# Weight-ring slots moved apart by lines of 16 bytes, and rows of h given a stride of 2064 bytes

**Profile.** The page is one execution under the profiler, slowest core; times in us unless marked ns, Lnnn a source line. Parts: engine busy times, 40 slices in busy tenths (PEclk is TensorE's granted clock), DMA queues, the critical chain, the costliest instruction groups (busy, mean ns, idle before and its releaser), DMA issues.

```text
span 959.6 us, 13592 instructions
## 1 busy us (share of the span) xinstructions
PE 949.9 (99%) x5054; PEld 803.8 (84%) x5054; DVE 713.6 (74%) x1271; ACT 522.6 (54%) x892; POOL 23.1 (2%) x34
## 2 busy tenths in 40 slices
PE   9999999999999999999999999999999999999996
PEld 7888888888888888888887888888888888888885
DVE  7585766678756777777699887887988969875553
ACT  7564445456536665666556456555655645564442
POOL 0020000000011110000000000000000000000000
PEclk9999999999999999999999999999999999999999
DMA  8853743466557775556545656564556585655552
GB/s 341 345 177 132 269 168 130 175 215 230 180 172 220 220 220 187 187 187 235 172 173 178 217 199 202 179 244 169 194 194 216 190 321 208 222 185 176 176 175 88
DMA packets 57073, 193.51 MB, mean 202 GB/s; under 512 B 6448, under 2 KB 9392, under 8 KB 56368
## 3 DMA queue, kind: packets, MB, share of 16 engines
q1 hardware_dynamic: 54128, 188.71, 55.5%
q0 software_dynamic: 2304, 3.15, 1.9%
q10 hardware_dynamic: 576, 0.79, 0.2%
HBM read 187.38 MB, written 2.10 MB: 197 GB/s over the span
## 4 chain that ended last, share of the span: by engine, by line
PE 96%; DVE 1%; issue 1%; DMA 1%; ACT 0%; SPq 0%; POOLq 0%; POOL 0%; DVEq 0%; ACTq 0%
PE bank L1277 24%; PE bank L1287 13%; PE bank L1257 9%; PE bank L1258 9%; PE bank L1259 9%; PE bank L1328 8%; PE bank L1326 8%; PE bank L1327 8%; PE bank L1226 2%; PE bank L1376 2%; PE bank L1396 2%; PE bank L1267 2%; DMA raw<-in_w_s_dram 1%; DVE w_lo L764 0%; PE bank L1515 0%
## 5 line engine op out<-in xcount | busy, mean ns | idle before, releaser
L764 DVE TENSOR_TENSOR w_lo<-raw,w_hi 128x1024 fp32r<-128x1024 f32 (+2 forms) x326 | 372.9, 1173 | 78.8 <-ACT w_hi L540 77.0
L540 ACT ACTIVATE w_hi<-raw 128x1024 fp32r<-128x1024 f32 (+2 forms) x326 | 324.9, 1019 | 145.4 <-PE bank L1259 78.7
L1277 PE MATMUL bank<-hT,w_hi 128*128 128x512 f32 x976 | 236.8, 392 | 0.0
L1277 PEld LDWEIGHTS bank<-hT,w_hi 128*128 128x128 f32 x976 | 178.4, 188 | 35.0 <-DVE big L864 0.5
L1287 PE MATMUL bank<-hT,w_lo 128*128 128x256 f32 x976 | 132.1, 284 | 0.0
L1287 PEld LDWEIGHTS bank<-hT,w_lo 128*128 128x128 f32 x976 | 126.4, 191 | 6.4 <-issue 0.2
L1328 PE MATMUL bank<-w_hi,hT 128*128 128x512 f32 x284 | 110.8, 390 | 0.0
L1327 PE MATMUL bank<-w_lo,hT 128*128 128x512 f32 x284 | 110.6, 389 | 0.0
L1326 PE MATMUL bank<-w_hi,hT 128*128 128x512 f32 x284 | 110.6, 389 | 0.0
L1257 PE MATMUL bank<-w_hi,ybuf 128*128 128x512 f32 x264 | 103.8, 393 | 0.0
L1258 PE MATMUL bank<-w_lo,ybuf 128*128 128x512 f32 x264 | 102.9, 390 | 0.0
(11 more groups left out here) (184 smaller groups left out, 1020.2 us busy)
## 6 DMA issues: line engine op xcount, KB each, us to landing
raw<-in_w_s_dram SPq DMA_DIRECT2D x314, 512.0 KB, 4.3
bias_t<-in_bias_dram SPq DMA_DIRECT2D x24, 384.0 KB, 3.2
bias_t<-chosen POOLq DMA_DIRECT2D x16, 192.0 KB, 5.8
raw<-in_w_s_dram SPq DMA_DIRECT2D x6, 456.0 KB, 7.8
merged<-in_x_dram SPq DMA_DIRECT2D x2, 1024.0 KB, 12.4
raw<-in_w_s_dram SPq DMA_DIRECT2D x8, 256.0 KB, 3.3
big<-in_x_dram SPq DMA_DIRECT2D x1, 2048.0 KB, 10.5
big<-in_x_t_dram SPq DMA_DIRECT2D x7, 256.0 KB, 7.1
```

Source lines behind the costliest of these rows:

```text
L540: nc.scalar.activation(halves(g)[0], source(g), ACT.Copy).then_inc(hi_ready, 1)
L764: nc.vector.tensor_tensor(low, source(g), high.bitcast(F32), ALU.subtract).then_inc(lo_ready, 1)
L1277: ins = mm(bank[base(c) + n][:, :], wh[:, e, n * P:(n + 1) * P], hl_t[:, n_kt * j + e, :, :], start=j == 0 and e == 0, stop=last and e == ...
```

**Timings so far.**

| what | before |
|---|---|
| median of 3 runs | 961.0 us (960.85 to 961.37) |
| span of the profiled execution | 959.6 us |
| TensorE busy | 949.9 us (99%) |
| VectorE, ScalarE busy | 713.6 us (74%), 522.6 us (54%) |
| chain that ended last | PE 96%, DVE 1%, issue 1%, DMA 1% |
| TensorE waiting for another engine, all waits | 1.8 us |
| granted TensorE clock | 1.00 in every stretch up to 900 us, 0.97 after it |
| mean of a 512-column matmul, line 1259 on `ybuf` | 389 ns (x200) |
| mean of a 512-column matmul, line 1257 on `ybuf` | 393 ns (x264) |
| mean of a 256-column matmul, line 1287 on `hT` | 284 ns (x976) |

**Reference program.**

```python
h = _rmsnorm(x, ln_g)
(qa, ka, va, za, qb, ckv, iq, ik, iw, zb, qc, kc, vc, zc, ga, gb, gc) = _split_cols(h @ w_in)
ya = _mixer_a(qa, ka, va, sink, t5_bias) * silu(za)      # windowed attention
yb = _mixer_b(qb, rmsnorm(ckv), iq, ik, iw, w_uk, w_uv, t5_bias) * silu(zb)   # top-64 sparse attention
yc = _mixer_c(qc, kc, vc, c_rel_bias) * silu(zc)         # chunked attention
merged = sigmoid(ga) * (ya @ w_pa) + sigmoid(gb) * (yb @ w_pb) + sigmoid(gc) * (yc @ w_pc)
out = _rmsnorm(x + merged @ w_o, final_g)
```

**Modification.** Each slot of the rings gets a start of its own, a few lines of 16 bytes behind the multiple of 4096 bytes: 0, 1, 4 and 16 lines in `w_hi`, and 2, 3, 8 and 24 lines in `w_lo`. The rows of `hT` get 16 bytes behind their 2048. The tiles allotted behind these three move by 896 bytes in all. No instruction is added or taken away; only addresses differ.

```diff
+LINE = 4
+HI_AT = [1024 * i + LINE * n for i, n in enumerate((0, 1, 4, 16))]
+LO_AT = [1024 * i + LINE * n for i, n in enumerate((2, 3, 8, 24))]
...
-        w_hi = sb("w_hi", [P, RING, 1024], F32R)
-        w_lo = sb("w_lo", [P, RING, 1024], F32R)
-        hT = sb("hT", [P, KT, 2, SEQ], F32R)
+        w_hi = sb("w_hi", [P, RING * 1024 + LINE * 16], F32R)
+        w_lo = sb("w_lo", [P, RING * 1024 + LINE * 24], F32R)
+        hT_t = sb("hT", [P, KT, 2 * SEQ + LINE], F32R)
...
+        hT = hT_t[:, :, 0:2 * SEQ].rearrange("p k (a s) -> p k a s", a=2)
         h_hi, h_lo = hT[:, :, 0, :], hT[:, :, 1, :]
...
-            return [w[:, g % RING, 0:width(g)] for w in (w_hi, w_lo)]
+            return [w[:, at[g % RING]:at[g % RING] + width(g)] for w, at in ((w_hi, HI_AT), (w_lo, LO_AT))]
...
-                nc.scalar.activation(w_hi[:, g, 0:KW], raw[:, g, 0:KW], ACT.Copy).then_inc(hi_half, 1)
+                nc.scalar.activation(halves(g)[0][:, 0:KW], raw[:, g, 0:KW], ACT.Copy).then_inc(hi_half, 1)
```

More of the change, by code:

```diff
@@ L661, in _ @@
                 sc.wait_ge(raw_half[g], 16)
-                nc.scalar.activation(w_hi[:, g, 0:KW], raw[:, g, 0:KW], ACT.Copy).then_inc(hi_half, 1)
+                nc.scalar.activation(halves(g)[0][:, 0:KW], raw[:, g, 0:KW], ACT.Copy).then_inc(hi_half, 1)
                 sc.wait_ge(raw_in[g], 16)
-                nc.scalar.activation(w_hi[:, g, KW:2 * KW], raw[:, g, KW:2 * KW], ACT.Copy).then_inc(hi_ready, 1)
+                nc.scalar.activation(halves(g)[0][:, KW:2 * KW], raw[:, g, KW:2 * KW], ACT.Copy).then_inc(hi_ready, 1)
             for c, (kind, b, u) in enumerate(CHUNKS):
@@ L1047, in _ @@
                 ve.wait_ge(hi_half, g + 1)
-                nc.vector.tensor_tensor(w_lo[:, g, 0:KW], raw[:, g, 0:KW], w_hi[:, g, 0:KW].bitcast(F32),
+                nc.vector.tensor_tensor(halves(g)[1][:, 0:KW], raw[:, g, 0:KW], halves(g)[0][:, 0:KW].bitcast(F32),
                                         ALU.subtract).then_inc(lo_half, 1)
@@ L1052, in _ @@
                 ve.wait_ge(hi_ready, g + 1)
-                nc.vector.tensor_tensor(w_lo[:, g, KW:2 * KW], raw[:, g, KW:2 * KW],
-                                        w_hi[:, g, KW:2 * KW].bitcast(F32), ALU.subtract).then_inc(lo_ready, 1)
+                nc.vector.tensor_tensor(halves(g)[1][:, KW:2 * KW], raw[:, g, KW:2 * KW],
+                                        halves(g)[0][:, KW:2 * KW].bitcast(F32), ALU.subtract).then_inc(lo_ready, 1)
                 if g == 0:
```

**After the run.** The kernel now needs 0.95% more time.

| | before | after |
|---|---|---|
| median | 961.2 us (960.85 to 961.37) | 970.3 us (969.89 to 970.61) |
| ratio, after to before | | 1.0095, 95% interval 1.0081 to 1.0108 |
| span of the profiled execution | 959.6 us | 968.8 us |
| TensorE busy | 949.9 us | 959.6 us |
| TensorE waiting for another engine | 1.8 us | 1.4 us |

The account below looks back on a forecast made before the run. The prediction took TensorE to bound the kernel, counted up to 5.8 us of excess over 389 ns (2.9 + 1.8 + 1.1), and expected about half back: 961.0 - 3.0 = 958.0 us, between 953.5 and 961.5 us.

Parts of the forecast that it names:

- TensorE sets the time: Whole kernel: TensorE is busy 949.9 of 959.6 us; the change counts only if it reaches TensorE, through each matmul's length.
- the excess over 389 ns: 512-column matmuls slower than the best 389 ns, on sums, y and line 1277; taken as the most better placement returns.
- the 5.8 us counted: Most that could be gained: 2.9 us on line 1277, 1.8 us with the sums, 1.1 us on line 1257 with y.
- The step that failed: Most 512-column matmuls: already at 389 ns with slots a power of two apart, so nothing general was expected to be gained.
- new bad relations: Rings, h and tiles behind: moved relations may turn bad while old ones end, so about half the excess was expected back.
- The way named to the other side: Lines 1277 and 1287: odd 16-byte starts cost 3 ns per matmul, 5.9 us, ending near 967 us; slower by over 0.2%: 0.10.

**Why the prediction was wrong.**

It said 958.0 us, faster by 3.0; the kernel takes 970.3 us, slower by 9.1.

The main cause: the change took from TensorE's operands the common start that they had. Before, weights, h and y all start 128 bytes past a multiple of 512 in a partition, and a matmul of 512 columns on them takes 389 to 393 ns; after, nearly every pair starts differently, many off a multiple of 32 bytes, and the same matmuls take 392 to 398 ns. That is shown from both sides, for the operands taken together. With slots spread in lines of 512 bytes, which keep the common start, the kernel took 961.3 us, as before; with slots spread in the change's lines of 16 bytes, and h and y as before, 969.2 us. With only the tiles moved, by multiples of 128 bytes, so that they differ, it took 974.1 us. And with all operands at one start, sums included, 959.2 us (192 bytes past a multiple of 512) and 959.3 us (256 past it). The place of the common start counts too: with all operands moved on by the same 16 bytes, the kernel took 970.2 us.

Point by point:

- That TensorE sets the time, and the change acts through how long a matmul takes, was right. TensorE's busy time grew by 9.7 us, its waits stayed under 2 us, VectorE's and ScalarE's instructions took the same time.
- That the excess over 389 ns comes from placement was right for the products of the sums. They were slow (394 to 398 ns) because the sums start at 256 while the weights start at 128; with both at 256 they took 389 to 390 ns, and the change itself brought 392 to 395 ns, about 0.6 us less in all ((3 + 0 + 5) ns x 80). For the rest of the excess it was wrong: with all operands at 256 the wide matmuls of q, k and z still took 392 ns and the first line on y 393 ns, so 4.0 of the 5.8 us counted (2.9 + 1.1) could not be had by giving the operands one start.
- The step that failed: "The quiet matmuls, most of them, already run at 389 ns with slots a power of two apart, so nothing general is waiting there". The sum counted only what could be gained, up to 5.8 us, and put what the quiet matmuls (those at 389 ns) had to lose at nothing; it named new bad relations, but without a price. The gates' products of h, quiet before at 389 to 390 ns, take 394 ns after. There are over 3,000 matmuls of 512 columns, and most were quick because their operands shared a start. The slow sums, read together with the addresses, were the hint: the one operand that starts elsewhere was the one that was slow, so moving all others elsewhere should have been expected to slow them too.
- The way named to the other side, 3 ns more on each of the wide and narrow matmuls of q, k and z and 967 us, had the right sign and, for the wide ones, the right size (392 to 395 ns, 2.9 us). It was wrong on the narrow ones of 256 columns (284 to 283 ns), and left out the products where a ring moves. There the gates on h took 5, 5 and 4 ns more, x 284 = 4.0 us, and y 5 x 264 + 4 x 264 + 3 x 200 = 3.0 us more. That its 967 us lies near the 970.3 us measured is in part luck.
- Its mechanism, rows of h that start at single lines of 16 bytes, is one part of the cause. With the ring's slots alone in such lines, and rows of h as before, the kernel already took 969.2 us, 7.8 us of the loss. All operands 16 bytes later, none moved against another, took 970.2 us. But tiles moved only by 256, 640 and 896 bytes, all at multiples of 128, took 974.1 us. Each of the last two alone costs about as much as the change or more, and the two do not add up.

The sum of all groups by their mean durations comes to some 11 us, above the 9.1 measured; ends of matmuls are modelled, so the distance between starts (0.227 to 0.230 us in the products of y) is the safer size.

What stays open: the stride of h was not run alone; where between 16 and 64 bytes the step lies was not tried; and why 16 bytes cost at all is not shown. Nor is there a rule for a single pair of operands. In the run with the ring's slots alone in lines of 16 bytes, weights 256 bytes past h's start cost the wide matmuls of q, k and z nothing (229.4 ns between starts, 230.3 before). In the run with the tiles moved by multiples of 128, products of the sums with the high ring took 394 to 396 ns although both operands stood at 128. What is shown is that operands that all share one start are quick at 128 (all but the sums), 192 and 256 bytes past a multiple of 512.

**What to carry to other kernels.**

Where TensorE is busy throughout, look at the starts of its operands before moving anything: give the moving and the stationary tiles the same start within 512 bytes, at a multiple of 64 (128, 192 and 256 were quick here), and check any padding or new tile ahead of them for what it does to the tiles behind. Where one group of matmuls of the same shape is some nanoseconds slower than its likes, compare the places of its operands with theirs; moving one tile may bring it level. And when the slow minority is explained by a property, ask what the quick majority owes to it.

**What the runs showed of the hardware.**

- A float32 matmul of 512 columns with a new weight block each time starts every 0.226 to 0.227 us at full clock (granted clock 1.00) in the kernel before, where its operands share a start, and every 0.230 to 0.232 us after the change, where they do not. With all other engines quiet it is 0.226 against 0.232 us.
- Starts that agree but lie 16 bytes off, at 144, cost as much as the change (970.2 against 970.3 us); agreeing starts at 64-byte multiples (128, 192 and 256 past a multiple of 512) are equally quick, 389 ns in the gates' products of h.
- Differing starts cost with no 16-byte displacement in play: in the last products of the run with tiles moved by multiples of 128, all that moved started at 0 and all that was stationary at 256, and they took 390 to 392 ns, against 389 where both start at 128. The same 256 bytes cost nothing in the q, k and z products of the run with the ring's slots alone moved (229.4 ns between starts, against 230.3 before), so distance alone does not tell the cost.
- The recorded duration of a weight load did not change (188 ns in the large groups before and after), so that column of the profile does not show this cost.
